# Recurrent branch of a hybrid layer: queries and gate moved ahead of the last forget products, rows turned in pairs, value products placed between mixing steps, two weight blocks loaded 2 MB at a time

**Trace summary.** One profiled execution on the slowest core, in us unless ns is written; L12 is line 12 of the kernel. 1 busy time (PEld: TensorE's weight loads), 2 busy tenths in 40 slices (PEclk: granted clock), 3 DMA queues, 4 the chain that ended last, 5 costly groups with the idle time before them and its releaser, 6 DMA issues.

```text
span 856.3 us, 10487 instructions; the slowest of 8 cores (846.9 to 856.3 us)
## 1 busy us (share of the span) xinstructions
PE 749.3 (88%) x3502; PEld 369.7 (43%) x3502; DVE 246.1 (29%) x426; ACT 194.9 (23%) x312; POOL 0.2 (0%) x4
## 2 busy tenths in 40 slices
PE   7999999989999999896998997677877787876775
PEld 6866645644665567332775332222222222222221
DVE  4845653346420013323852321111101111000001
ACT  5732221335321312112752310000000000001001
POOL 0000000000000000000000000000000000000000
PEclk9999999989999999898898999977777878798887
DMA  8999999999999969999999999999999999999993
GB/s 243 329 316 340 339 330 341 342 289 332 324 292 328 327 242 311 327 329 331 342 350 327 293 345 348 343 330 347 349 342 344 347 343 346 337 345 337 350 340 128
DMA packets 31987, 277.06 MB, mean 324 GB/s; under 512 B 4353, under 2 KB 4673, under 8 KB 7937
## 3 DMA queue, kind: packets, MB, share of 16 engines
q1 hardware_dynamic: 31200, 273.51, 94.7%
q10 hardware_dynamic: 738, 2.89, 1.2%
HBM read 275.86 MB, written 0.52 MB: 323 GB/s over the span
## 4 chain that ended last, share of the span: by engine, by line
PE 63%; DMA 27%; DVE 3%; another core or an unknown queue 3%; ACT 2%; issue 2%; ACTq 0%; DVEq 0%; SPq 0%
PE psum L642 33%; DMA raw<-in_w_up 17%; PE psum L659 11%; DMA raw<-in_w_down 6%; PE psum L664 6%; PE psum L727 6%; DMA raw<-in_wk_x 4%; PE psum L704 2%; PE psum L639 1%; PE psum L750 1%; PE psum L716 1%; DMA raw<-in_w_in 1%; ACT high L874 1%; DVE low L1138 1%
## 5 line engine op out<-in xcount | busy, mean ns | idle before, releaser
L642 PE MATMUL psum<-raw,hx 128*64 128x512 f32 x736 | 197.9, 687 | 52.2 <-DMA raw<-in_w_up 24.2
L642 PEld LDWEIGHTS psum<-raw,hx 128*64 128x64 f32 x736 | 59.9, 153 | 176.3 <-issue 175.3
L1036 ACT ACTIVATE part<-psum 64x512 f32<-64x512 f32 x59 | 35.0, 594 | 411.2 <-PE psum L642 390.4
L642 PE MATMUL psum<-raw,act_op 128*64 128x512 f32 x352 | 95.9, 695 | 28.4 <-DMA raw<-in_w_down 28.3
L642 PE MATMUL psum<-raw,own_op 128*64 128x512 f32 x448 | 106.8, 605 | 0.0
L642 PEld LDWEIGHTS psum<-raw,act_op 128*64 128x64 f32 x352 | 30.5, 156 | 93.6 <-issue 93.5
L659 PE MATMUL psum<-hl,high 128*128 128x512 f32 x256 | 63.6, 402 | 2.0 <-ACT high L884 1.9
L1138 DVE TENSOR_TENSOR low<-raw,high 128x1024 fp32r<-128x1024 f32 x40 | 48.6, 1222 | 41.5 <-ACT high L874 40.3
L659 PEld LDWEIGHTS psum<-hl,high 128*128 128x128 f32 x256 | 49.0, 194 | 14.8 <-issue 4.5
L642 PEld LDWEIGHTS psum<-raw,own_op 128*64 128x64 f32 x448 | 32.4, 138 | 48.0 <-issue 45.6
L874 ACT ACTIVATE high<-raw 128x1024 fp32r<-128x1024 f32 x39 | 40.9, 1056 | 41.8 <-PE psum L659 24.1
(11 more groups left out here) (227 smaller groups left out, 624.5 us busy)
## 6 DMA issues: line engine op xcount, KB each, us to landing
raw<-in_w_in SPq DMA_DIRECT2D x72, 1024.0 KB, 13.4
raw<-in_w_gate SPq DMA_DIRECT2D x22, 2048.0 KB, 48.7
raw<-in_w_up SPq DMA_DIRECT2D x22, 2048.0 KB, 48.4
raw<-in_w_down SPq DMA_DIRECT2D x20, 2048.0 KB, 53.4
raw<-in_w_out SPq DMA_DIRECT2D x16, 1024.0 KB, 20.3
raw<-in_w_proj_b SPq DMA_DIRECT2D x8, 1024.0 KB, 10.6
raw<-in_w_proj_a SPq DMA_DIRECT2D x8, 1024.0 KB, 10.4
raw<-in_wq_x SPq DMA_DIRECT2D x4, 1024.0 KB, 32.9
```

Source lines behind the costliest of these rows:

```text
L642: last = pe.matmul(bank[BANK[b]][rows, :], own_operand(b, k), raw[n][:, f], start=k < 2 and (k, b[0]) != (0, "dn"), stop=k >= rows_of(b) - 2)
L1036: act.activation(part[to, :], bank[BANK[b]][other, :], ACT.Copy).then_inc(part_ready, 1)
```

**Starting point.**

| | before |
|---|---|
| time, median of 3 runs | 862.57 us (860.84 to 906.8) |
| the profiled execution's own time | 857.8 us |
| its span on the slowest core | 856.3 us |
| TensorE busy | 749.3 us (88%) |
| VectorE, ScalarE busy | 246.1 us (29%), 194.9 us (23%) |
| moved by DMA | 277.06 MB, mean 324 GB/s |
| chain that ended last | PE 63%, DMA 27% |
| GB/s in 40 slices, highest and lowest behind the first and ahead of the last | 350 and 242 |
| landing after issue, median | w_in 13.4 us (1 MB), w_out 20.3 us (1 MB), w_up 48.4 us (2 MB) |

**Computes.**

```python
def rmsnorm(x, g):
    var = jnp.mean(x * x, axis=-1, keepdims=True)
    return (x * lax.rsqrt(var + EPS)) * g

def reference(x, mem, positions, norm_mix, w_in, ...):
    # SEQ 512, D_MODEL 2048, CHUNK 64, 8 recurrent heads of 128, 16 window heads of 64, N_MEM 256, D_FF 5632
    proj = rmsnorm(x, norm_mix) @ w_in
    q_a, f_a, i_a, g_a, q_b, k_b, v_b, gate_a, gate_b = jnp.split(proj, IN_OFFSETS, axis=-1)
    o_a = hgrn2_mixer(q_a, f_a, i_a, g_a, lb_table[l], hg_norm[l])    # gated linear recurrence, f forget, i values
    o_b = swa_mixer(q_b, k_b, v_b, positions, sw_sinks[l])           # window 128, rotary, sinks
    merged = sigmoid(gate_a) * (o_a @ w_proj_a) + sigmoid(gate_b) * (o_b @ w_proj_b)
    x = x + merged @ w_out
    x = x + cross_attn(rmsnorm(x, norm_x), rmsnorm(mem, norm_mem), wq_x, wk_x, wv_x, wo_x)
    hf = rmsnorm(x, norm_ffn)
    x = x + (silu(hf @ w_gate) * (hf @ w_up)) @ w_down
    return rmsnorm(x, norm_final)
    f = lb + (1.0 - lb) * sigmoid(f_pre); k = 1.0 - f       # in hgrn2_mixer
    # per chunk, head and step t: S = f_t * S + k_t v_t^T;  o_t = q_t . S
    o = rmsnorm_per_head(o) * norm_g * silu(g)
```

**Change tried.** The order of the window phase changes: 37 pieces of other blocks now stand between the end of f and the mixing, the W_i pieces go between four groups of mixing steps (each tile of block 0 with the tile of block 1), and 8 pieces in place of 4 are left behind them. Both W_i blocks have accumulators of their own. Scaling of the queries, the sigmoid gate of g and the turning of the queries stand ahead of the last f pieces; the window's rows are turned in pairs; own rows, scan and levels come fewer pieces behind f. The loads of the second gate block (gB) and of w_out are 2 MB in place of 1 MB. Four SBUF places come free after each group of W_i pieces in place of after all. The splits of the memory weights are planned two pieces ahead in place of five, and the warm-up has 22 products in place of 14.

```diff
--- before.py
+++ after.py
@@ -48,7 +48,7 @@
 LEVELS = [32, 16, 8, 4, 2, 1]
 NL = len(LEVELS) + 1
 CK, WIDE = 4, 8
-WIDE_BLOCKS = ("fg", "fu", "dn")
+WIDE_BLOCKS = ("gB", "wo", "fg", "fu", "dn")
 PK = 2
 
 X_PARTS = KT // PK
@@ -77,13 +77,13 @@
 
 
 LIGHT_SHARES = (20, 20)
-BEHIND_SCAN = 4
+AHEAD_OF_MIXING, BEHIND_SCAN = 37, 8
 
 
 def window_phase():
 
     heavy = pieces_of([t for c in range(2) for t in tiles_of(("f", c))])
-    values = pieces_of([t for c in range(2) for t in tiles_of(("i", c))])
+    values = [pieces_of([t]) for k in range(KT // CK) for t in (tiles_of(("i", 0))[k], tiles_of(("i", 1))[k])]
     keys = pieces_of(tiles_of(("kv", 0)))
     first, second, *light = [pieces_of(tiles_of((name, c))) for name, n in (("qb", 2), ("qa", 2), ("ga", 2), ("gA", 4), ("gB", 4), ("pb", 4)) for c in range(n)]
     light = [piece for block in light for piece in block]
@@ -97,7 +97,12 @@
     for i, pieces in enumerate(LIGHT_SHARES):
         order += light[taken:taken + pieces] + rest[2 * i:2 * i + 2]
         taken += pieces
-    return order + light[taken:-BEHIND_SCAN] + values + light[-BEHIND_SCAN:]
+    order += light[taken:taken + AHEAD_OF_MIXING]
+    beside = light[taken + AHEAD_OF_MIXING:-BEHIND_SCAN]
+    groups = KT // CK
+    for i in range(groups):
+        order += beside[len(beside) * i // groups:len(beside) * (i + 1) // groups] + values[2 * i] + values[2 * i + 1]
+    return order + light[-BEHIND_SCAN:]
 
 
 _window = window_phase()
@@ -153,10 +158,12 @@
 
 SLOT = 8
 WINDOW_END = END["f", 1]
-ROWS_FROM, LEVELS_FROM, LEVEL_PIECES = 3, 21, 3
+ROWS_FROM, LEVELS_FROM, LEVEL_PIECES = 3, 12, 3
 SCORES_BEHIND = WINDOW_END + LEVELS_FROM + LEVEL_PIECES * NL + 1
-MIXED_FROM = SCORES_BEHIND + 3
-MIXED_BEHIND = [MIXED_FROM + (FIRST["i", 0] - 2 - MIXED_FROM) * k // (KT - 1) for k in range(KT)]
+VALUES_FROM = [min(p for p, (_, b, k, *_) in enumerate(PIECES) if b == ("i", 0) and k >= 4 * m) for m in range(KT // CK)]
+VALUES_UNTIL = [max(p for p, (_, b, k, *_) in enumerate(PIECES) if b == ("i", 1) and k < 4 * m + 4) for m in range(KT // CK)]
+MIXED_BEHIND = [VALUES_FROM[k // 4] - 2 - (3 if k % 4 < 2 else 0) for k in range(KT)]
+assert MIXED_BEHIND[0] > SCORES_BEHIND + 1
 FORGETS_KB, SCORES_KB, LEVEL_KB, SCAN_KB = (160, 144), (152, 168), 112, 120
 ALWAYS_KB = tuple(range(64, 112, SLOT)) + (136, 204, 212)
 HIGH_SLOT_KB, MERGED_KB, OWN_OP_KB, GATES_KB = 128, 0, 176, 184
@@ -168,8 +175,7 @@
 ERAS += [(kb, SCORES_BEHIND + 1, NP) for kb in FORGETS_KB]
 ERAS += [(kb, MIXED_BEHIND[-1] + 1, NP) for kb in SCORES_KB]
 ERAS += [(MEM_LOW_KB + SLOT, MIXED_BEHIND[3] + 1, MEM_UNTIL), (OWN_ROWS_KB, MIXED_BEHIND[7] + 1, OWN_ROWS_UNTIL), (MEM_KB + SLOT, MIXED_BEHIND[11] + 1, MEM_UNTIL)]
-ERAS += [(kb, END["i", 1], NP) for kb in (24, 56)]
-ERAS += [(kb, END["i", 1], MEM_UNTIL) for kb in (MEM_KB, MEM_LOW_KB)]
+ERAS += [(24, VALUES_UNTIL[2], NP), (56, VALUES_UNTIL[0], NP), (MEM_KB, VALUES_UNTIL[3], MEM_UNTIL), (MEM_LOW_KB, VALUES_UNTIL[1], MEM_UNTIL)]
 ERAS += [(kb, END["mv", 0], NP) for kb in (HIGH_SLOT_KB, MEM_LOW_KB, MEM_LOW_KB + SLOT)]
 ERAS += [(HIGH_SLOT_KB, WINDOW_END, HIGH_SLOT_UNTIL)]
 ERAS += [(GATES_KB, -1, END["ga", 1]), (FORGETS_KB[1], END["f", 0], END["f", 1])]
@@ -208,9 +214,10 @@
 
 OWN_BLOCKS = [b for b in sorted(END, key=END.get) if b[0] not in ("f", "kv", "mk", "mv")]
 OWN_INDEX = {b: i for i, b in enumerate(OWN_BLOCKS)}
-STREAMED = [b for b in sorted(END, key=END.get) if b[0] not in ("f", "mk", "mv", "pa")]
+STREAMED = [b for b in sorted(END, key=END.get) if b[0] not in ("f", "i", "mk", "mv", "pa")]
 BANK = {b: 4 + i % 2 for i, b in enumerate(STREAMED)}
 BANK.update({("pa", c): c for c in range(4)})
+BANK.update({("i", c): 6 + c for c in range(2)})
 BANK_BEFORE = {b: STREAMED[i - 2] if i >= 2 else None for i, b in enumerate(STREAMED)}
 
 UPPER = ("qa", "gB", "pb")
@@ -224,17 +231,17 @@
 
 
 HALVED = 4
-WARM_UP = 14
-
-
-SPLIT_AHEAD = 5
+WARM_UP = 22
+
+
+SPLIT_AHEAD, MEM_SPLIT_AHEAD = 5, 2
 H_AHEAD = 3
 SPLIT_BEHIND = {p: [] for p in range(-1, NP)}
 _behind_piece = -1
 for _q in range(NP):
     if _q in SPLIT:
         _free = HI_FREE[SPLIT[_q]]
-        _behind_piece = max(_behind_piece, -1 if _free is None else _free, _q - 1 - SPLIT_AHEAD)
+        _behind_piece = max(_behind_piece, -1 if _free is None else _free, _q - 1 - (MEM_SPLIT_AHEAD if PIECES[_q][1][0] in ("mk", "mv") else SPLIT_AHEAD))
         SPLIT_BEHIND[_behind_piece].append(_q)
 
 
@@ -263,29 +270,29 @@
         e = END["f", c]
         at(e, ("forget", c))
         for h in range(4):
-            at(e + 2 + 4 * h if c else FIRST["qb", 1] + 3 * h - 3 if h else behind(e, 1), ("forget_scan", c, h))
+            at(e + 1 + 2 * h if c else FIRST["qb", 1] + 3 * h - 3 if h else behind(e, 1), ("forget_scan", c, h))
 
     s = max(END["kv", 0], END["qb", 1]) + 2
     at(s, ("rope_tables",), act=1)
-    at(behind(s, 4), ("rope",))
-    at(behind(s, 7), ("rope_keys",))
-    at(behind(s, 10), ("sw_turned",), pe=-1)
-    at(behind(s, 12), ("sw_scores",))
-    at(behind(s, 13), ("sw_max",))
-    at(behind(s, 15), ("sw_shift",), act=1)
-    at(behind(s, 18), ("sw_probs",))
-    at(behind(s, 22), ("sw_probs_turned",), pe=-1)
-    at(behind(s, 25), ("sw_out",), pe=-1)
-    e = max(WINDOW_END, behind(s, 25))
-    at(e + 1, ("late_constants",), ("queries_scaled",))
-    at(e + 3, ("queries",), pe=-1)
-    for k in range(KT):
-        at(WINDOW_END + ROWS_FROM + 2 * k, ("rows", k))
+    at(behind(s, 3.5), ("rope",))
+    at(behind(s, 5.5), ("rope_keys",))
+    at(behind(s, 7.5), ("sw_turned",), pe=-1)
+    at(behind(s, 9), ("sw_scores",))
+    at(behind(s, 10), ("sw_max",))
+    at(behind(s, 12), ("sw_shift",), act=1)
+    at(behind(s, 14), ("sw_probs",))
+    at(behind(s, 18), ("sw_probs_turned",), pe=-1)
+    at(behind(s, 20), ("sw_out",), pe=-1)
     e = WINDOW_END
-    at(END["ga", 1] + EVAC + 2, ("gate_sigmoid",))
-    at(e + 18, ("own_turned",))
-    at(e + 20, ("scan",), act=1)
-    at(e + 21, ("gate_g",))
+    w = max(behind(s, 20), END["ga", 1] + EVAC) + 1
+    assert w + 4 < e, (s, w, e)
+    at(w, ("late_constants",), ("queries_scaled",), ("gate_sigmoid",))
+    at(w + 2, ("gate_g",))
+    at(w + 3, ("queries",), pe=-1)
+    for pair in range(KT // 2):
+        at(e + ROWS_FROM + 4 * pair, ("rows", pair))
+    at(e + 8, ("own_turned",))
+    at(e + 10, ("scan",), act=1)
     for n in range(NL + 1):
         at(e + LEVELS_FROM + LEVEL_PIECES * n, ("level", n), pe=LEVEL_PIECES)
     at(SCORES_BEHIND, ("scores",))
@@ -295,7 +302,7 @@
     for c in range(2):
         p = END["i", c] + EVAC
         at(p + 1, ("scan_square", c), ("mean", f"o{c}"), ("root", f"o{c}"), ("scan_gate", c))
-    at(x - 1, ("turn", "oa", 0))
+    at(x + BEHIND_SCAN - 1, ("turn", "oa", 0))
     at(FIRST["pa", 0] + 7, ("turn", "oa", 1))
     at(MEM_UNTIL, ("mem_load",))
     for i in range(X_PARTS):
@@ -693,16 +700,17 @@
                         last = pe.matmul(bank[6][:, t * P:(t + 1) * P], rstd_t[t].to_broadcast([P, P]), ident[:, :], start=True, stop=True)
                     last.then_inc(S("rstd_spread"), 1)
 
-                def rows_(k):
+                def rows_(pair):
 
                     pe.wait_ge(S("ident_in"), 32)
                     pe.wait_ge(S("forget_taken"), 2 * TT)
-                    if k >= 2:
-                        pe.wait_ge(S("rows_kept"), 2 * (k - 1))
-                    for x in range(2):
-                        for t in range(TT):
-                            last = pe.transpose(bank[2 * (k % 2) + x][:, t * P:(t + 1) * P], hl(k)[:, t, x, :].bitcast(F32), ident[:, :])
-                    last.then_inc(S("rows_turned"), 1)
+                    for k in (2 * pair, 2 * pair + 1):
+                        if pair:
+                            pe.wait_ge(S("rows_kept"), 2 * (k - 1))
+                        for x in range(2):
+                            for t in range(TT):
+                                last = pe.transpose(bank[2 * (k % 2) + x][:, t * P:(t + 1) * P], hl(k)[:, t, x, :].bitcast(F32), ident[:, :])
+                        last.then_inc(S("rows_turned"), 1)
 
                 def scores():
 
@@ -945,9 +953,9 @@
                     act.wait_ge(S("scan_mask_set"), 1)
                     act.activation(logf_t[:, :], own_forgets[:, :, :].rearrange("p h n -> p (h n)"), ACT.Ln).then_inc(S("own_logs"), 1)
 
-                def rows_(k):
-                    act.wait_ge(S("rows_turned"), k + 1)
-                    for x in range(2):
+                def rows_(pair):
+                    for k, x in ((2 * pair, 0), (2 * pair, 1), (2 * pair + 1, 0), (2 * pair + 1, 1)):
+                        act.wait_ge(S("rows_turned"), k + 1)
                         act.activation(hl(k)[:, :, x, :], bank[2 * (k % 2) + x].rearrange("p (t n) -> p t n", t=TT), ACT.Copy).then_inc(S("rows_kept"), 1)
 
                 def scores():
```

**Outcome.** Slower: a run takes 2.4% more time than it did.

| | before | after |
|---|---|---|
| time, median | 866.91 us (4 runs, 860.84 to 906.8) | 886.12 us (4 runs, 884.28 to 891.31) |
| ratio, 95% interval | | 1.0238 [1.013, 1.0347] |
| profiled execution's own time, span | 857.8, 856.3 us | 885.47, 883.9 us |
| mean GB/s of the slowest core | 324 | 313 |
| TensorE busy | 749.3 us | 765.5 us |

The forecast was 855 us in a range of 846 to 863 us; the change made the kernel slower by 2.4 per cent, with 1.3 to 3.5 as the interval. Single executions of several kernels, the one before included, come out some per cent longer, up to 905 to 930 us, with pairs of cores at a low clock; ratios leave them out, medians and counts of pairs do not, and for the kernel with single rows and later levels the four of nine executions at 887 to 889 us are left out too.

A forecast was written before the change was run, and what follows sets the result against it. The prediction took transfers to set the end from about 369 us on, leaving 10.2 us of earlier DMA idle time to win. 5.5 + 2.5 - 0.5 = 7.5 us turned 862.6 into 855 us, range 846 to 863 us (8 of 10).

The forecast's parts named there:

- Only the idle time of the transfers, 10.2 us, can be won or lost in the window phase: Before about 369 us, only idle DMA time can be won: 1.6 + 2.2 + 6.4 = 10.2 us.
- a microsecond of TensorE there counts only if it lets a transfer start: Window phase: TensorE time saved counts only if a transfer that had no free buffer can start; no separate size.
- The hole of 6.4 us at 300 to 320 us closes: Mixing spread over some 37 pieces, values between, frees buffers every group; wins 5.5 of the 6.4 us idle.
- 2.5 us from the early queries and fewer steps between pieces: Queries and gate g ahead of f's last products, rows in twos, earlier levels: returns about 2.5 of 3.8 us idle transfers.
- 0.5 us for the 2 MB loads: Wider loads free 2 MB at a time, fewer places hold them before mixing ends; charged 0.5 us.
- the strongest way to a slower kernel: 2 MB loads wait at the queue's head for two adjacent buffers until mixing ends; 10.2 us more, 873 us.
- the forecast gain of 7.5 us: Whole kernel: 5.5 + 2.5 - 0.5 = 7.5 us saved, 862.6 becomes 855 us.

**Why the prediction was wrong.**

**The main cause.** In the traced execution of the changed kernel three of the four pairs of cores were held at a granted clock of 0.81 for the window phase, from 201 us on; in the other three executions one to three pairs ended as late. TensorE is busy for all of that stretch. On a core at 0.81 its mixing products take 433 ns in place of 389 and its products with the own frames 706 ns in place of 601, and it ends the W_i products 22 us later (345.4 against 323.4 us) than a core at full clock that ran the same instructions in the same execution. The transfers of the late core then stand idle for 38 of the 380 us from 140 to 520 us, those of the other for 15, and it ends 26 us later (883.9 against 857.7 us). The slowest core sets the time, so this is the measured loss: 886 us. With the same instructions and loads, and zeros in the own frames' operand and so in all that is computed from it, no core of the traced execution was at 0.81 there, and the kernel took 868 us, 1.0009 [0.9973, 1.0044] of the kernel before.

**Only the idle time of the transfers, 10.2 us, can be won or lost in the window phase: the step that failed.** The prediction said that a microsecond of TensorE there counts only if it lets a transfer start. That held: the late core lost its time as 23 us more of idle transfers. But it took the idle time of before as the bound of what could be lost, and carried TensorE's clock over from the profile before. There TensorE was busy for 20.00 of every 20 us from 240 to 320 us while the transfers ran at 0.89, 0.99, 0.98 and 0.68: both near their limit, and by the list of places a load waits for a piece some 17 to 39 ahead of the one that needs it. The change cut that distance from 19 to 13 pieces in the second gate block and from 37 to 29 for the first load of w_out. A TensorE that is 22 us late uses it up: transfers idle for 14.2 us at 320 to 340 us, since the next load waits for buffers that the mixing holds. No term of the sum and no rival had the clock in it.

**The hole of 6.4 us at 300 to 320 us closes: right.** Its DMA share went from 0.68 to 0.99 and 1.00. With the old order of the pieces put back, cores at full clock ended at 866 us against 862 us: the order is worth about 4 us, by four pairs.

**2.5 us from the early queries and fewer steps between pieces: right in the stretches it named.** There the transfers' share went from 0.92 and 0.89 (at 180 and 240 us) to 1.00 and 0.99 on one core at full clock and to 0.90 and 0.99 on the other, which gives back 3.6 and 1.6 us. The wait for the queries shrank from 3.7 to 0.9 us, and putting the queries back cost cores at full clock 4 us. But a wait of 1.9 us for the turned rows was added at 191 us and one of 6.3 us for the turned operand of w_proj_a behind W_i, and the wait for the first level (1.7 us) moved to 195 us.

**0.5 us for the 2 MB loads: mis-sized.** They idle the transfers for 8.4 to 9.8 us at 200 to 220 us, where a load for two adjacent buffers stands at the head of the queue. That was the mechanism named as the strongest way to a slower kernel, priced at the idle time of before, 10.2 us. Yet it decided nothing: with 1 MB loads the hole went, one of 13.4 us opened at 440 to 460 us, a core at 0.81 still ended at 887.5 us, and the kernel took 889 us.

**No gain at full clock either.** On pairs at full clock the changed kernel ends at 862 us against about 859 us for the kernel before, and the forecast gain of 7.5 us is not there. The idle time of the transfers from 140 to 520 us is 15 and 19 us on its two cores at full clock, and was 11 to 15 us on cores of the kernel before: the holes that closed were replaced by the one at 200 to 220 us and smaller ones, as at 360 us (0.90). Which part of the change makes the 3 us is open. Taking out the order, the early queries or the 2 MB loads each made these pairs 3 to 5 us later, single rows and later levels made them 1.5 us earlier (860.4 us), and these runs were not side by side with the changed kernel.

**What brings the clock down.** With the rows one by one and the levels three pieces later, everything else of the change kept, the kernel took 867 us in the median of nine executions. Five of them took 864 to 867 us, the four others 887 to 889 us. Together 5 of 36 pairs of cores were late, that is ended at 877 to 900 us, where the kernels with rows in pairs and real data had 40 of 92. With single rows alone it took 868 us, on another chip, where the kernel before was undisturbed as well, and with a longer wait of TensorE (3.1 us) just ahead. That the drop in the window phase depends on the data is shown by the zeros. That the rows in pairs are its occasion is likely, not shown: a wait of 8.7 us put in ahead of them did not make late pairs go away (895 us), with the old order of pieces one pair was at 0.81 before 140 us, and which of two, the denser turning or TensorE coming back from short waits at full clock, matters, stays open. One thing the traces add: with real data, none of the 14 pairs of the changed kernel and its variants of which a core had been at half clock between 170 and 200 us was at 0.81 in the window phase, and 6 of the 14 others were; but the kernel with the added wait and the one with the queries behind f had such a half clock on every pair in their traces, and late pairs in other executions. The Trainium skill, "TensorE: Matmul & The Clock Gate", section "Seeing it yourself", puts a peak-current limiter at 13/16 of the clock once three cores of a die run dense matmuls; the trace of the changed kernel agrees with the number (0.81) and not with the whole die (cores 4 and 5 at 0.81, 6 and 7 at 1.00).

**What to carry to other kernels.**

Look at the spans and clocks of all cores first: when cores with the same instructions differ by 20 us, look for the clock before reading one core's waits, and a run of the same kernel with zeros in one operand tells what the clock costs. Look at it behind the stretch too: in the kernel before with the same zeros four cores fell to 0.81 later on, and it took 875 us. Where two resources are both near full, idle time of one does not bound what a change can lose; ask what the other does when it gets a fifth slower, and how many buffers lie between. In this kernel's one queue a load for two adjacent buffers holds back all loads behind it, so the list of places should be read for the largest step in the piece that frees them (here from piece 95 to 103, and from 144 to 155).

**What the hardware showed unexpectedly.**

- A granted clock of 0.81 sets in within 2 us on both cores of a pair while the other pair of the die stays at 1.00, and holds for some 155 us, with matmuls of 128x512 at 433 in place of 389 ns.
- In the window phase it depends on data: 9 of 16 pairs at 877 to 900 us with real operands, 2 of 40 with zeros in the own frames' operand and what hangs on it.
- Its price depends on where it falls: about 10 us behind the window phase (867 to 869 us against 855 to 860 us in one execution), 20 to 26 us in it.
